# VectorE's order in the attention stage built from a list, the row-sum reciprocal folded to one pass, quotients on Pool, and the tail spread over the engines

**Profiler page.** The page is one execution under the profiler, slowest core; times in us unless marked ns, Lnnn a source line. Parts: engine busy times, 40 slices in busy tenths (PEclk is TensorE's granted clock), DMA queues, the critical chain, the costliest instruction groups (busy, mean ns, idle before and its releaser), DMA issues.

```text
span 1603.7 us, 56014 instructions; the slowest of 8 cores (1591.8 to 1603.7 us)
## 1 busy us (share of the span) xinstructions
PE 1468.5 (92%) x22931; PEld 738.9 (46%) x22978; DVE 884.8 (55%) x1184; ACT 1385.9 (86%) x1946; POOL 316.4 (20%) x295
## 2 busy tenths in 40 slices
PE   3889999999996899999999999999999999998993
PEld 1334444444432454455555444455544454454541
DVE  6868878877967552213554122464222356566657
ACT  3588888787774899999999999999999988898992
POOL 1224454445565110000110000011000010000000
PEclk9999999999997999999999999999999999999997
DMA  7963345335215311221122222211222031334444
GB/s 184 209 202 100 111 142 155 94 91 157 71 47 124 99 42 48 92 70 62 50 55 65 74 78 62 64 43 42 78 87 78 29 88 32 130 126 155 138 155 158
DMA packets 43961, 155.95 MB, mean 97 GB/s; under 512 B 5568, under 2 KB 7232, under 8 KB 41408
## 3 DMA queue, kind: packets, MB, share of 16 engines
q1 hardware_dynamic: 41696, 144.90, 28.7%
q0 software_dynamic: 2016, 7.47, 3.1%
HBM read 106.86 MB, written 52.95 MB: 100 GB/s over the span
## 4 chain that ended last, share of the span: by engine, by line
PE 74%; DVE 9%; issue 7%; ACT 6%; DMA 2%; POOL 1%; DVEq 0%; SPq 0%; POOLq 0%; ACTq 0%
PE psx L1128 26%; PE psx L974 13%; PE psx L1154 12%; PE psx L1170 6%; PE psx L1107 5%; ACT pt L1302 5%; PE psx L1024 2%; PE psx L1035 2%; DVE rc L1563 1%; PE psx L987 1%; PE psx L1045 1%; PE psx L1004 1%; PE psx L1091 1%; PE psx L1085 1%; DVE ob L1525 1%
## 5 line engine op out<-in xcount | busy, mean ns | idle before, releaser
L1302 ACT ACTIVATE pt<-psx 128x512 bf16<-128x512 f32 (+2 forms) x1306 | 1001.7, 898 | 54.2 <-PE psx L1128 50.3
L1128 PE MATMUL psx<-qr,kt 128*32 128x512 bf16 (+3 forms) x9216 | 744.4, 365 | 17.8 <-ACT pt L1302 9.9
L1128 PEld LDWEIGHTS psx<-qr,kt 128*32 128x32 bf16 x9216 | 300.7, 95 | 345.4 <-issue 239.2
L1154 PE MATMUL psx<-pt,vp 128*32 128x512 bf16 (+3 forms) x4608 | 340.0, 362 | 5.1 <-issue 3.5
L1509 DVE TENSOR_TENSOR rr<-psx,xo 128x512 f32<-128x512 f32 x128 | 88.0, 690 | 371.8 <-PE psx L1107 370.7
L1170 PE MATMUL psx<-pt,vp 128*32 128x512 bf16 (+3 forms) x2304 | 226.8, 363 | 2.1 <-issue 2.1
L1668 POOL TENSOR_TENSOR ps<-px,eb 128x512 bf16<-128x512 f32 x128 | 169.6, 1344 | 178.2 <-ACT px L1271 153.2
L1693 POOL COPY swp<-rc 64x512 f32<-64x512 f32 x31 | 19.5, 628 | 910.2 <-DVE rc L1548 910.2
L1107 PE MATMUL psx<-wo,g 128*32 128x512 bf16 x1792 | 156.2, 383 | 14.3 <-DVE g L1536 6.7
L1154 PEld LDWEIGHTS psx<-pt,vp 128*32 128x32 bf16 x4608 | 137.3, 96 | 65.0 <-issue 9.5
L974 PE MATMUL psx<-ho,w3g 128*128 128x512 bf16 x499 | 119.4, 383 | 5.6 <-DVE qst L1435 3.9
(11 more groups left out here) (140 smaller groups left out, 1599.1 us busy)
## 6 DMA issues: line engine op xcount, KB each, us to landing
xt<-xt SPq DMA_DIRECT2D x15, 2048.0 KB, 10.6
xo<-x_own SPq DMA_DIRECT2D x32, 512.0 KB, 4.3
r_spill<-rr SPq DMA_DIRECT2D x32, 512.0 KB, 3.1
xo<-r_spill SPq DMA_DIRECT2D x32, 512.0 KB, 4.3
out<-ob SPq DMA_DIRECT2D x32, 512.0 KB, 2.9
q_spill<-qst SPq DMA_DIRECT2D x32, 256.0 KB, 4.2
g_spill<-sg SPq DMA_DIRECT2D x16, 512.0 KB, 3.9
qr<-q_spill SPq DMA_DIRECT2D x32, 256.0 KB, 3.5
```

The costliest lines, as they stand in the source:

```text
L1128: m = e.matmul(PSX[rows, o:o + 512 - c0], lhsT=KT[hh][:, k0:k0 + 32], rhs=QR[m_ % 4][:, hh, c0:512], start=True, stop=not (diag and t == 0))
L1154: m = e.matmul(bank(VB)[32 * c:32 * c + 32, c0:512], lhsT=VP[:, kbs[t], 2 * hh, 32 * half:32 * half + 32], rhs=PT[(2 * d + hh) % 5][:, t, ...
L1302: m = e.activation(out=PT[k % 5][:, part, 0:w], in_=src, func=AF.Exp)
```

**Timings so far.**

| of the profiled execution, slowest core | |
|---|---|
| time of the profiled execution (span, core 6) | 1603.7 us |
| spans of the 8 cores | 1591.8 to 1603.7 us |
| TensorE busy | 1468.5 us, 92% |
| ScalarE busy | 1385.9 us, 86% |
| VectorE busy | 884.8 us, 55% |
| Pool busy | 316.4 us, 20% |
| mean granted TensorE clock, all cores | 0.978 to 0.982 |
| TensorE busy 560 to 1560 us (sum of eight stretches) | 965.7 of 1000 us |
| TensorE busy 560 to 660 us | 98.9 of 100 us |
| TensorE busy 800 to 1000 us | 195.2 of 200 us |
| TensorE busy 1300 to 1400 us | 90.0 of 100 us |
| TensorE busy 1400 to 1500 us | 92.5 of 100 us |
| TensorE busy 1560 to 1604 us | 17.5 of 44 us |

**Task.**

```python
# x (4, 8192, 1024) float32; all of it once (DEPTH = 1)
h = rmsnorm(x, norm_gain); proj = h @ w_in
q_lat, kv_lat, k_rope, q_s, k_s, v_s, gate = split(proj)
# group A: 8 heads, causal over the whole sequence (q and k: 64 + 32 rotary; v: 64)
q = rmsnorm(q_lat) @ w_q_b;  k_nope, v = rmsnorm(kv_lat) @ w_kv_b;  k_pe = rope(k_rope)
o_a = softmax(causal((q_nope k_nope^T + q_pe k_pe^T) * 96 ** -0.5)) @ v
# group B: 8 heads over 2 kv heads, window of 128, learned bias and sinks
o_b = windowed_attention(q_s, k_s, v_s, rel_bias, sinks)
y = concat([o_a, o_b]) * silu(gate)
return rmsnorm(x + y @ w_out, final_norm)
```

**Patch.** VectorE's program for attention no longer follows the slots one after the other. A host-side function, vector_order, lays out a list by an estimated time: reads of accumulators and of filler banks stand at their slots, and reciprocals, squares, gates and output blocks go where the estimate leaves a gap, or are forced ahead of what needs them. The row sums of a chunk are folded from 64 rows by 512 columns to 128 rows by 256 columns, so that one reciprocal of 128x256 serves the chunk; Pool makes the fold, spreads the result back to both halves and multiplies the quotients. The plan of the filler pieces changes a little too. In the tail the last chunk's quotients read the accumulator bank itself, ScalarE copies row sums and makes the squares of the last four output blocks, the last two residual blocks are loaded ahead into the space of two gate buffers, the last two outputs have buffers of their own, and the last matmuls stand in another order. What is computed stays the same.

```diff
+        XG = [SB("xg%d" % i, [128, 1024], F32, g_off + 4096 * i) for i in range(2)]
...
-        for part, (lo, hi, more) in enumerate(((0, cut, 5 * n_os + len(keys) - 16), (cut, NS - 20, 3 * (len(split) - n_os) + 16))):
+        for part, (lo, hi, more) in enumerate(((0, cut, 5 * n_os + len(keys) - 16 + 32), (cut, NS - 20, 3 * (len(split) - n_os) + 16 + 0))):
...
-            while n_here < 3 and (debt >= 0.5 * UNIT or urgent or at_split // n_os and k >= NS - 10):
+            while n_here < 3 and (debt >= 0.5 * UNIT or urgent or at_split // n_os and k >= NS - 14):
...
-                                on_at.setdefault(min(k + 6, NS), []).append(2 * jj + i // 2)
-                                ob_at.setdefault(min(k + 8, NS), []).extend([4 * jj + i - 1, 4 * jj + i])
-                                reader += 0.0
+                                on_at.setdefault(min(k + 8, NS), []).append(2 * jj + i // 2)
+                                ob_at.setdefault(min(k + 10, NS), []).extend([4 * jj + i - 1, 4 * jj + i])
...
-        tail = [(g, pc) for g in range(8) for pc in range(2)] + [(g, 2) for g in range(8)]
+        tail = [(g, pc) for g in range(6) for pc in range(2)] + [(g, 2) for g in range(4)]
+        tail += [(g, pc) for g in (6, 7) for pc in range(2)] + [(g, 2) for g in range(4, 8)]
...
+        def out_home(b):
+            return OB[b % 2] if b < NOB - 2 else XO[b % 2]
+        def vector_order():
+            start = [0.0]
+            for k in range(NS):
+                start.append(start[-1] + max(act_units(k), pe_units(k) + UNIT * len(fill[k])))
+            urgent, behind = [], []
+            for k in range(NS):
+                p, j, hh, s = slots[k]
+                at = start[min(2 * (k // 2) + 2, NS)]
+                if k in ga_at:
+                    behind.append((start[max(k - 5, 0)], 300.0, ("ga", ga_at[k])))
+                    urgent.append((at, 0.0, ("by", ("ga", ga_at[k]))))
+                if k in gy_at:
+                    behind.append((start[max(k - 5, 0)], 960.0, ("gy", gy_at[k])))
+                    urgent.append((at, 0.0, ("by", ("gy", gy_at[k]))))
+                if s == last_slot(j) and hh == 0 and k < NS - 2:
+                    m = cidx[(p, j)]
+                    if m >= 2:
+                        urgent.append((at, 0.0, ("by", ("rec", m - 2))))
+                    urgent.append((at + 450.0, 1400.0, ("acc", m, k // 2)))
+                    behind.append((start[min(k + 6, NS)], 1750.0, ("rec", m)))
+                for n, en in enumerate(fill[k]):
+                    if en[0] in ("os", "op") and en[4] < last_pc(en[0]):
+                        continue
+                    if en[0] == "op":
+                        b = 4 * en[1] + en[2]
+                        if en[3] == 0 and b >= 4:
+                            urgent.append((at, 0.0, ("by", ("ob", b - 4))))
+                        if en[3] == 1:
+                            behind.append((at + 1100.0 + 216.0 * (n + 1) + 700.0, 1310.0, ("jnk", b)))
+                    urgent.append((at + 1100.0 + 216.0 * (n + 1), 1400.0 if en[0] == "kn" else 700.0, ("fill", en)))
+                for m in on_at.get(k, []):
+                    urgent.append((at, 0.0, ("by", ("jnk", 2 * m + 1))))
+                for b in ob_at.get(k, []):
+                    behind.append((start[min(k + 1, NS)], 1250.0, ("ob", b)))
+            for b in ob_at.get(NS, []):
+                behind.append((start[NS], 1250.0, ("ob", b)))
+            behind.sort(key=lambda en: en[0])
+            after = {("gy", jj): [("rec", cidx[(3, later[jj])] if jj < NSL - 1 else cidx[(2, later[jj])])] for jj in range(NSL)}
+            after.update({("ga", j): [("rec", cidx[(0, j)])] for j in range(NSL)})
+            out, now = [], 0.0
+            def take(en):
+                if en not in behind:
+                    return now
+                behind.remove(en)
+                t = now
+                for what in after.get(en[2], []):
+                    t = by(what)
+                if en[2][0] == "ob":
+                    t = by(("jnk", en[2][1]))
+                out.append(en[2])
+                return max(t, en[0] if t < en[0] else t) + en[1]
+            def by(what):
+                t = now
+                for en in [en for en in behind if en[2][0] == what[0] and en[2][1] <= what[1]]:
+                    if en in behind:
+                        t = take(en)
+                return t
+            for at, cost, what in urgent:
+                if what[0] == "by":
+                    now = by(what[1])
+                    continue
+                n = 0
+                while n < len(behind):
+                    en = behind[n]
+                    if max(now, en[0]) + en[1] > at + 200.0:
+                        n += 1
+                        continue
+                    now = max(now, en[0])
+                    now = take(en)
+                    n = 0
+                now = max(now, at) + cost
+                out.append(what)
+            while behind:
+                now = take(behind[0])
+            return out
...
+                    events.append((last_piece[("op", 4 * NSL - 9)] + 4.5 + 0.001 * m, 2, "xg", m))
...
+                elif kind == "xg":
+                    g = n - 2 * NOB + 2
+                    b = out_rows(n % NOB)
+                    wait_filled(q, ("op", NSL - 4 + g, 3, 1))
+                    q.wait_ge(s_rst[b % 4], 16 * (b // 4 + 1))
+                    transfer_before(last)
+                    e.dma_start(out=XG[g][:], in_=r_dram[b * 128:(b + 1) * 128, :]).then_inc(s_xg[g], 16)
+                    last.append((s_xg[g], 16))
...
+                    if n < NOB - 3:
+                        transfer_before(last)
+                    e.dma_start(out=out_d[out_rows(n) * 128:(out_rows(n) + 1) * 128, :], in_=out_home(n)[:]).then_inc(s_out[n % 2], 16)
...
-                    q.wait_ge(s_af, 2 * len(chunks) - 1)
+                    q.wait_ge(s_yn, 3 * LAST + 4)
...
-            for i in range(2):
-                out_norm(NOB // 2 - 2 + i)
+            R = RC[LAST % 2]
+            q.wait_ge(s_pv, NS)
+            q.wait_ge(s_sm, 3 * LAST)
+            e.activation(out=SWP[:], in_=bank(TB)[64:128, :], func=AF.Copy).then_inc(s_sm, 1)
+            q.wait_ge(s_rj, LAST + 1)
+            q.wait_ge(s_sp, 2 * LAST)
+            e.activation(out=R[64:128, 256:512], in_=R[0:64, 0:256], func=AF.Copy).then_inc(s_sp, 1)
+            e.activation(out=R[0:64, 256:512], in_=R[64:128, 0:256], func=AF.Copy).then_inc(s_sp, 1)
+            for b in range(NOB - 4, NOB):
+                for hf in range(2):
+                    wait_read(q, ("op", b // 4, b % 4, hf))
+                q.wait_ge(s_osq, b)
+                q.wait_ge(s_oss, 2 * (b // 2 - 2) + 2)
+                e.activation(out=JNK[:], in_=RR[b % 4][:], func=AF.Square, accum_out=SS4[:, b // 2 % 2, 0, b % 2:b % 2 + 1]).then_inc(s_osq, 1)
+                if b % 2:
+                    out_norm(b // 2)
...
-                    e.tensor_tensor(out=R[:, hf * 512:(hf + 1) * 512], in0=b, in1=XO[m % 2][:, hf * 512:(hf + 1) * 512], op=ALU.add).then_inc(s_fr[bk], 1)
-                    if en[0] == "op" and hf == 1:
-                        for h2 in range(2):
-                            wait_read(q, ("op", j, i, h2))
-                        if ob >= 1:
-                            q.wait_ge(s_osq, ob)
-                        if ob >= 4:
-                            q.wait_ge(s_oss, 2 * (ob // 2 - 2) + 2)
-                        e.scalar_tensor_tensor(out=JNK[:], in0=R[:], scalar=1.0, in1=R[:], op0=ALU.mult, op1=ALU.mult,
-                                               accum_out=SS4[:, ob // 2 % 2, 0, ob % 2:ob % 2 + 1]).then_inc(s_osq, 1)
+                    e.tensor_tensor(out=R[:, hf * 512:(hf + 1) * 512], in0=b, in1=X[:, hf * 512:(hf + 1) * 512], op=ALU.add).then_inc(s_fr[bk], 1)
+            def square_row(ob):
+                R = RR[ob % 4]
+                for h2 in range(2):
+                    wait_read(q, ("op", ob // 4, ob % 4, h2))
+                if ob >= 1:
+                    q.wait_ge(s_osq, ob)
+                if ob >= 4:
+                    q.wait_ge(s_oss, 2 * (ob // 2 - 2) + 2)
+                e.scalar_tensor_tensor(out=JNK[:], in0=R[:], scalar=1.0, in1=R[:], op0=ALU.mult, op1=ALU.mult,
+                                       accum_out=SS4[:, ob // 2 % 2, 0, ob % 2:ob % 2 + 1]).then_inc(s_osq, 1)
             def out_block(b):
                 q.wait_ge(s_oss, 2 * (b // 2) + 2)
                 q.wait_ge(s_fgl, 16)
-                if b >= 2:
+                if 2 <= b < NOB - 2:
                     q.wait_ge(s_out[b % 2], 16 * (b // 2))
-                e.scalar_tensor_tensor(out=OB[b % 2][:], in0=RR[b % 4][:], scalar=SS4[:, b // 2 % 2, 2, b % 2:b % 2 + 1], in1=FG[:], op0=ALU.mult, op1=ALU.mult).then_inc(s_ob, 1)
```

(187 more changed lines are left out.)

**Estimate beforehand.** TensorE was taken to set the time in attention, with the tail a chain of its own; 1602 us less 12 (tail) less 8 (TensorE's idle time) gave 1582 us, range 1573 to 1593.

**After the run.** Change in run time: -0.41%.

| | before | changed |
|---|---|---|
| time, median of 7 runs | 1604.67 us | 1597.32 us |
| ratio of the times, 95% interval | | 0.9959 (0.9943 to 0.9975) |
| spans of the 8 cores, profiled execution | 1591.8 to 1603.7 us | 1575.4 to 1595.0 us |
| VectorE busy, slowest core | 884.8 us | 800.4 us |
| Pool busy, slowest core | 316.4 us | 420.9 us |

In some executions of these kernels (one of seven before and changed, two of four for the kernel of experiment 3) the cores of one die ran at a lower clock; the medians include them and the ratios do not, so kernels are compared by the ratios and by the spans of the profiled executions.

The account below looks back on a forecast made before the run.

Parts of the forecast that it names:

- The tail: After the last row-sum product: one reciprocal, two output blocks, four squares and the residual wait leave VectorE's chain, 12 us less.
- Attention: Causal-attention stage: reads placed at their slots give back 5 to 10 us of TensorE's idle time, say 8.
- The strongest objection: In attention, bank reads behind a reciprocal or square: two 0.5 us stalls per 31 chunks, 1613 us; slower by over 0.5%: 0.04.
- Pool's longer chain: In attention, Pool's five operations for a chunk, some 3 us more each, named as a possible way to a slower kernel.

Follow-up runs that it names:

- experiment 3: The kernel before, with only the count that paces filler pieces ahead of the cut raised by 32: ratio 0.9937 (0.9913 to 0.9962), spans 1584.4 to 1591.9 us.

**Why the prediction was wrong.**

**The main cause.** The kernel became 0.4% faster (ratio 0.9959, 0.9943 to 0.9975) and not 1.2%, because the new VectorE list takes the gate of the first pair of heads up to five slots early, and with it, for four of the eight slabs, ahead of the read of the last filler bank of the slab before. That gate waits for its load, the load starts only when the last filler bank of the slab before is complete, and the read of this bank stands behind the gate. VectorE waited 45.4 us for these loads in 7 waits, TensorE 12.5 us in 4 waits for the bank reads behind them (slowest core; 9.2 to 12.5 on the eight), and behind the longest of them, 3.94 us, its granted clock was 0.51 over 5 us. With that gate alone put behind the reads again, the changed kernel took 0.9843 of the time before (0.9822 to 0.9864), a mean span of 1569.8 us instead of 1586.7. An early gate alone in the kernel before, there at seven slabs, made it slower, 1.0103 (1.0082 to 1.0125), by 17.0 us from the end of chunk 0 to the end of chunk 23, the stretch in which this placement costs the changed kernel 16.7.

**The tail: right.** The forecast was 12 us less, from one reciprocal, two output blocks and four squares off VectorE's chain and the residuals loaded ahead. Measured on the mean of the cores: 31.5 to 19.8 us, 11.7 less. From the last sums to the last output block it was 28.7 us and is 16.3. A little of this is not the tail's own work: with the new share of filler pieces alone the tail was already 1.5 us shorter (30.0 us).

**Attention: the step that failed.** The forecast was that reads placed at their slots, with VectorE's reciprocals halved, give 8 us of TensorE's idle time back. Attention from the first to the last accumulation came out 2.5 us longer (1049.4 against 1046.9). With the gate put back it came out 15.0 us shorter (1031.9), nearly twice the 8, and 6.2 us of that the new share of fillers gives alone; so attention gains more than was forecast without this placement, and the placement costs more than that whole gain. The mistake was to take VectorE's freed time for freed latency: the list orders by an estimate of time, and I did not follow what each entry placed early waits for. The load of the gate's buffer starts only when the last bank of the slab before is complete, and that is the very bank whose read the gate overtakes; both stand in the kernel's code and could be read there without a run.

**The strongest objection: nearly the mechanism, wrong operation and size.** It named a static order that makes a bank read wait, but behind a reciprocal or square, 31 times two stalls of 0.5 us, and Pool's longer chain. Neither showed. What showed was seven gates that wait for a load, 45.4 us in all, with the bank reads behind four of them holding TensorE for up to 3.9 us on the slowest core. Pool's work is the same in the kernel without the loss.

**A term left out.** The prediction put no price on the changed share of filler pieces. Alone in the kernel before it took 0.9937 of the time (0.9913 to 0.9962), a mean span 7.5 us shorter, mostly in chunks 24 to 30 (210.7 us instead of 217.1). From that kernel to the changed one with the gate put back, attention becomes another 8.8 us shorter (1040.7 to 1031.9) and the tail 10.4. The 8.8 us belong to the list, the fold, Pool's quotients and the rest of the plan together; they are near the 8 forecast, and were not separated. So by mean spans the change is worth 26.2 us without its one bad placement, and that placement costs 16.9. Without it the median was 1578.8 us, close to the 1582 forecast, but that closeness is in part luck, as the share of the fillers, counted at nothing, is in it.

**Sizes.** TensorE's waits for the residual adds average 10.4 us over the cores, and the placement costs 16.7 us from the end of chunk 0 to the end of chunk 23. A late accumulator copy, behind another of these gates, adds 1.8 us. On the fastest core, where the clock fell behind one wait only, that is nearly all: this stretch takes 775.5 us, 11.5 more than the same core with the gate put back, and its waits for the adds and the copy are 9.3 and 1.9. On the slowest core, where the clock fell behind all four and once more at 810 us, it takes 787.3 us, 23.7 more, against waits of 12.5 and 1.9. The 9.3 us that are left there point to the lower clock and to the time until ScalarE is busy again (1.18 us of the 5 around the end of the longest wait); their shares were not measured apart.

**What to carry to other kernels.**

When an operation is moved ahead on an engine that works in order, list every semaphore that it waits for and follow each to what releases it. If that is a load whose start depends on work near the new place, the operation blocks all that stands behind it, however idle the engine is on average. An order built from estimated times needs the start times of the loads in its estimate as well as the durations of the engine's own operations. And when a change has several parts, price each edit of a schedule constant too: here one such constant was worth 0.6%.

**What the runs showed of the hardware that was not expected.**

- **A stall can cost more than its length, and not the same on each core.** Behind a wait of 3.94 us TensorE's granted clock was 0.51 from 715 to 720 us and 0.81 in the next 5 us. On the slowest core five stretches of 20 us between 560 and 1140 us have a mean clock of 0.88 to 0.91, four of them at such gates; on the fastest (span 1575.4 us, longest wait 2.4 us) one has 0.91. Length alone did not decide it: on the fastest core waits of 2.36 us at 644 and at 1120 us were followed by 5 us at 1.00 and at 0.66. The spans of the eight cores spread over 12.5 to 19.6 us in six of the seven executions of the changed kernel, and over 10.0 to 10.6 us in three of the four with the gate behind the reads.
- **An engine waits for its next instruction even if the one behind it is ready.** VectorE stood 10.65 us for the load, the last 4 of them with a complete bank to read. The Trainium skill, Trainium Architecture — The Big Picture, "Inside one NeuronCore", says that each engine has its own instruction stream and that engines synchronize only through semaphores; the trace agrees, and shows the price of this gate's place in such a stream: 16.7 us of this kernel.
- **Being idle half of the time was no protection.** VectorE was busy 50% of the span in the kernel that lost time and 51% in the one without the loss.
